# Distance bias of an attention layer: shifted on chip in five 0/1-weighted steps instead of through a skewed DMA

## The reference, cut to what the change touches

A full decoder layer: RMS norm, one input projection, sparse attention beside a gated MLP, an output projection, then a retrieval layer that gathers 16 experts for each of 8 heads and each token. The change touches the distance bias that is added to the attention scores, and the way in which the position rows `pe` of the compression reach SBUF.

## Time and profile before

| | before |
|---|---|
| median of 3 executions | 441.4 us (440.5 to 441.67) |
| the profiled execution | 441.54 us |
| its span, slowest core (core 7) | 439.7 us (cores: 432.6 to 439.7) |
| granted TensorE clock, mean of a core | 0.868 to 0.906 |
| PE / DVE / ACT / POOL busy on core 7 | 80% / 41% / 38% / 22% |
| DMA, mean over the span | 325 GB/s, 143.01 MB |
| chain that ended last | DMA 65%, PE 19%, DVE 10% |

### The profile page before, as it was taken

The page is one execution under the profiler, slowest core; times in us unless marked ns, Lnnn a source line. Parts: engine busy times, 40 slices in busy tenths (PEclk is TensorE's granted clock), DMA queues, the critical chain, the costliest instruction groups (busy, mean ns, idle before and its releaser), DMA issues.

```text
span 439.7 us, 7581 instructions; the slowest of 8 cores (432.6 to 439.7 us)
## 1 busy us (share of the span) xinstructions
PE 351.0 (80%) x3198; PEld 234.9 (53%) x3198; DVE 182.5 (41%) x389; ACT 168.0 (38%) x294; POOL 96.8 (22%) x92
## 2 busy tenths in 40 slices
PE   0485998979997989788647659998999878779675
PEld 0453786757876777262313227787666555556300
DVE  4972243469668786210101888997110000000100
ACT  3731212137445985100102016684556444445100
POOL 2100000009900000000000138544555333332000
PEclk9999899999998999867565657898999999999966
DMA  8999999999999999999999999999999999999992
GB/s 241 335 330 334 341 335 342 316 321 331 332 349 335 336 342 338 331 332 345 339 338 343 314 316 314 336 335 344 335 335 339 330 320 327 339 341 330 343 327 94
DMA packets 23047, 143.01 MB, mean 325 GB/s; under 512 B 4667, under 2 KB 5324, under 8 KB 6129
## 3 DMA queue, kind: packets, MB, share of 16 engines
q1 hardware_dynamic: 11996, 83.27, 55.9%
q0 software_dynamic: 9216, 58.64, 39.8%
q10 hardware_dynamic: 1802, 0.63, 0.8%
HBM read 150.72 MB, written 0.28 MB: 343 GB/s over the span
## 4 chain that ended last, share of the span: by engine, by line
DMA 65%; PE 19%; DVE 10%; SPq 2%; issue 2%; ACT 1%; POOL 1%; ACTq 0%; POOLq 0%; DVEq 0%
DMA ring<-in_tiles 42%; DMA slot<-in_peer_u,rows_once 15%; DMA slot<-in_peer_v,rows_moved 8%; PE bank L462 4%; PE bank L769 3%; PE bank L476 2%; DVE spread L1463 2%; PE bank L779 1%; PE bank L448 1%; SPq L417 1%; DVE ring_lo L1138 1%; PE bank L851 1%; PE bank L679 1%; PE bank L449 1%; PE bank L452 1%
## 5 line engine op out<-in xcount | busy, mean ns | idle before, releaser
L1068 ACT COPY rowsT<-bank 128x512 f32<-128x512 f32 x128 | 66.1, 601 | 46.8 <-PE bank L769 46.6
L769 PEld LDWEIGHTS bank<-consts,slot 128*128 128x128 f32 x512 | 58.9, 147 | 30.7 <-DMA slot<-in_peer_u,rows_once 21.0
L769 PE MATMUL bank<-consts,slot 128*128 128x128 f32 x512 | 65.9, 285 | 10.7 <-DMA slot<-in_peer_u,rows_once 10.3
L448 PE MATMUL bank<-h_hi,w_hi 128*128 128x256 f32 x128 | 38.2, 298 | 27.3 <-DVE ring_lo L1138 27.3
L903 ACT CAST w_hi<-ring 128x1024 fp32r<-128x1024 f32 x24 | 24.2, 1043 | 52.0 <-DMA ring<-in_tiles 50.6
L448 PEld LDWEIGHTS bank<-h_hi,w_hi 128*128 128x128 f32 x128 | 25.7, 201 | 33.4 <-DVE ring_lo L1138 18.0
L1552 DVE TENSOR_TENSOR acted<-acted,own_weight 128x32 f32<-128x32 f32 x32 | 5.3, 211 | 87.9 <-ACT acted L1082 87.9
L1619 POOL DMA_INDIRECT slot<-in_peer_u,rows_once x28 | 32.3, 1154 | 35.5 <-PE bank L769 11.9
L476 PE MATMUL bank<-ring,hnT 128*32 128x256 f32 x256 | 27.6, 590 | 15.6 <-DMA ring<-in_tiles 14.8
L449 PE MATMUL bank<-h_lo,w_hi 128*128 128x256 f32 x128 | 37.4, 292 | 0.0
L452 PE MATMUL bank<-h_hi,ring_lo 128*128 128x256 f32 x128 | 37.1, 290 | 0.0
(11 more groups left out here) (324 smaller groups left out, 542.2 us busy)
## 6 DMA issues: line engine op xcount, KB each, us to landing
ring<-in_tiles SPq DMA_DIRECT2D x76, 1024.0 KB, 30.6
xT<-in_xT SPq DMA_DIRECT2D x4, 512.0 KB, 7.6
small<-in_small SPq DMA_DIRECT2D x1, 922.0 KB, 23.7
bias<-bias_rows ACTq DMA_DIRECT2D x4, 128.0 KB, 14.9
slot<-in_peer_u,rows_once POOLq DMA_INDIRECT x28, 26.8
slot<-in_peer_v,rows_once POOLq DMA_INDIRECT x16, 28.6
slot<-in_peer_v,rows_moved POOLq DMA_INDIRECT x16, 34.8
out<-y_rows SPq DMA_DIRECT2D x1, 256.0 KB, 2.0
```

Of the source, the lines that this page charges most:

```text
L448: pe.matmul(dst, hi[:, at], h_hi[:, c], start=(c == 0), stop=False)
L769: mm = pe.transpose(bank[:, b, P * (c % 4):P * (c % 4 + 1)], slot[SLOT_OF[n]][:, P * c:P * (c + 1)], eye)
L1068: act.copy(rowsT[:, i % TURNED, 4 * b:4 * (b + 1)].rearrange("p c r -> p (c r)"), bank[:, b])\
```

```diff
@@ -42,6 +42,7 @@
 EPS = 1e-6
 NEG = -1e30
 SPAN = OWN + T
+SHIFTS = (16, 8, 4, 2, 1)
 
 
 K_TILES = [("k", i) for i in range(4)]
@@ -163,7 +164,7 @@
         slot = [sb(f"slot{s}", (last + s) % RING * wide, [P, D]) for s in range(RING)]
         id_row = sb("id_row", (RING + 3) * wide, [P, PICKS + HALF])
         x_keep = sb("x_keep", (RING + 4) * wide + 2 * K, [P, DC, OWN])
-        A = (RING + 5) * wide + 4 * HALF
+        A = (RING + 5) * wide + 8 * HALF
         consts = sb("consts", A, [P, CONST_N])
         small = sb("small", A + 5120, [P, SMALL_N])
         B = A + 5120 + 7680
@@ -217,7 +218,12 @@
         rs_own = sb("rs_own", H + 4 * K + 512, [P, QUARTERS, OWN])
         rs_token = sb("rs_token", H + 8 * K + 576, [P, 4])
         sgb = sb("sgb", H + K, [P, SG_HEADS, OWN])
-        rows_sb = sb("rows_sb", H + 2 * K, [HEADS, SPAN])
+        pe_rows = sb("pe_rows", H + 2 * K, [P, 2 * KV, PAIRS])
+        skew = [sb(f"skew{k}", at, [P, KV, T + OWN - 1 - 16 - 8 * k])
+                for k, at in enumerate((B + 4 * K, (RING + 4) * wide + 4 * K))]
+        part_at = sb("part_at", H + 10 * K, [P, 1], I32)
+        part_bits = sb("part_bits", H + 10 * K + 32, [P, len(SHIFTS)], I32)
+        bit = sb("bit", H + 10 * K + 64, [P, 2, len(SHIFTS)])
         qu_rows = sb("qu_rows", C, [P, D // 4])
         hid_rows = sb("hid_rows", G + 6 * K, [P, 2, P])
         hid = sb("hid", H + 3 * K + 256, [P, 2 * KV, NCMP])
@@ -309,6 +315,7 @@
         eye, ones = con("eye"), con("ones")
         own = slice(OWN_AT, T)
 
+        BIAS_BANK = 3
         SCORE_BANK = (1, 2, 5, 6)
         CMP_BANK = (0, 7)
         QUERY_BANK = (1, 2)
@@ -332,8 +339,8 @@
         h_ready, h_own_ready, h_hi_ready, h_split = sem("h_ready"), sem("h_own_ready"), sem("h_hi_ready"), sem("h_split")
         w_hi_ready, w_split, w_split_pool, w_hi_used = (sem(n) for n in ("w_hi_ready", "w_split", "w_split_pool", "w_hi_used"))
         keys_ready = sem("keys_ready")
-        bias_rows_done, bias_rows_out = sem("bias_rows_done"), sem("bias_rows_out")
-        bias_stored, bias_in, bias_ready = sem("bias_stored"), sem("bias_in"), sem("bias_ready")
+        part_set, bias_spread, bias_scaled, bias_shifted, bias_ready = (sem(n) for n in (
+            "part_set", "bias_spread", "bias_scaled", "bias_shifted", "bias_ready"))
         k_out, q_out, kq_squared, kq_summed, kq_ready = (sem(n) for n in (
             "k_out", "q_out", "kq_squared", "kq_summed", "kq_ready"))
         gates_done, gates_exp = sem("gates_done"), sem("gates_exp")
@@ -400,6 +407,13 @@
             at = P * (i % 2 if not first else 1 - i % 2)
             return slice(at, at + P)
 
+        def shift_step(k):
+
+            width = T + sum(SHIFTS[k + 1:])
+            src = bank[:, BIAS_BANK:BIAS_BANK + KV] if k == 0 else skew[1 - k % 2]
+            dst = bias if k == len(SHIFTS) - 1 else skew[k % 2]
+            return src[:, :, 0:width], src[:, :, SHIFTS[k]:SHIFTS[k] + width], dst[:, :, 0:width]
+
         block = ctx.enter_context(nc.Block())
 
         @block.sync
@@ -490,8 +504,14 @@
 
                 pe.wait_ge(small_in_s, 16)
                 pe.wait_ge(bucket_in, 16)
-                pe.matmul(bank[0:HEADS, 6, 0:SPAN], par("rel", BUCKETS + 1), con("bucket", BUCKETS + 1), start=True,
-                          stop=True).then_inc(bias_rows_done, 1)
+                pe.wait_ge(rs_token_ready, 1)
+                rel = par("rel", BUCKETS + 1)
+                for h in range(HEADS):
+                    g, r = divmod(h, REP)
+                    mm = pe.matmul(bank[OWN * r:OWN * (r + 1), BIAS_BANK + g, 0:SPAN],
+                                   rel[:, h:h + 1].broadcast_to([BUCKETS + 1, OWN]), con("bucket", BUCKETS + 1),
+                                   start=True, stop=True, skip_group_check=True)
+                mm.then_inc(bias_spread, 1)
 
                 pe.matmul(bank[:, 7, 0:T], ones[0:1], con("valid", 1), start=True, stop=True).then_inc(valid_spread, 1)
 
@@ -507,7 +527,7 @@
                 pe.wait_ge(heads_set, 2)
                 pe.wait_ge(kq_squared, 1)
 
-                pe.wait_ge(bias_rows_out, 1)
+                pe.wait_ge(bias_shifted, 1)
                 pe.wait_ge(rs_token_ready, 2)
                 for j in range(2):
                     mm = pe.matmul(bank[:, 5 + j], con("heads"), kq_sq[:, 512 * j:512 * (j + 1)], start=True, stop=True)
@@ -580,7 +600,7 @@
                               kT[half, g // 2].rearrange("p b s -> p (b s)"), start=True, stop=True).then_inc(scored, 1)
 
 
-            pe.wait_ge(act_rows_in, 32)
+            pe.wait_ge(zeroed, 4)
             pe.wait_ge(gates_exp, 1)
             pe.wait_ge(pair_out, 4)
             for i in range(8):
@@ -919,27 +939,33 @@
                 act.wait_ge(h_own_ready, j + 1)
                 act.wait_ge(x_kept, j + 1)
                 act.activation(xT[:, at], xT[:, at], ACT.Square).then_inc(x_squared, 1)
-            act.dma_start(kv_pair[:, :, P:P + PAIRS], pe_in).then_inc(act_rows_in, 16)
+            act.dma_start(pe_rows[:], pe_in).then_inc(act_rows_in, 16)
             act.dma_start(sgb[0:1].rearrange("p h t -> p (h t)"), sg_b).then_inc(act_rows_in, 16)
             take_hi_tiles(1, 2)
             root(rs_x[:])
             take_hi_tiles(2, 3)
-            act.wait_ge(bias_rows_done, 1)
-            act.copy(rows_sb[:], bank[0:HEADS, 6, 0:SPAN]).then_inc(bias_rows_out, 1)
-
-            act.wait_ge(bias_rows_out, 1)
-            act.dma_start(bias_rows, rows_sb[:]).then_inc(bias_stored, 16)
-            take_hi_tiles(3, 6)
+
+            def scale_bias(k):
+
+                if k == 0:
+                    act.wait_ge(bias_spread, 1)
+                else:
+                    act.wait_ge(bias_shifted, k)
+                here, _, dst = shift_step(k)
+                act.activation(dst, here, ACT.Copy, scale=bit[:, 1, k:k + 1]).then_inc(bias_scaled, 1)
+
+            scale_bias(0)
+            take_hi_tiles(3, 4)
+            scale_bias(1)
+            take_hi_tiles(4, 6)
             act.wait_ge(k_out, 4)
             act.activation(kq_sq[:, 0:4 * T], kT[:].rearrange("p a b s -> p (a b s)"), ACT.Square).then_inc(kq_squared, 1)
+            scale_bias(2)
             take_hi_tiles(6, 7)
-            act.wait_ge(bias_stored, 16)
-            for r in range(REP):
-                skewed = bass.AP(bias_rows.tensor, r * SPAN, [[1, OWN], [REP * SPAN, KV], [1, T]])
-                act.dma_start(bias[OWN * r:OWN * (r + 1)], skewed).then_inc(bias_in, 16)
-
+            scale_bias(3)
             take_hi_tiles(7, 8)
             root(kq_rs[:, 0:4 * T])
+            scale_bias(4)
             take_hi_tiles(8, 9)
 
 
@@ -1122,6 +1148,21 @@
             for e in range(2):
                 dve.memset(con("heads")[HD * e:HD * (e + 1), HD * e:HD * (e + 1)], 1.0).then_inc(heads_set, 1)
 
+            dve.wait_ge(part_set, 1)
+            for k, s in enumerate(SHIFTS):
+                ins = dve.tensor_scalar(part_bits[:, k:k + 1], part_at[:], s.bit_length() - 1, 1, ALU.logical_shift_right,
+                                        ALU.bitwise_and)
+            link(ins)
+            link(dve.tensor_copy(bit[:, 0], part_bits[:]))
+            dve.tensor_scalar(bit[:, 1], bit[:, 0], -1.0, 1.0, ALU.mult, ALU.add)
+
+            def shift_bias(k):
+
+                dve.wait_ge(bias_scaled, k + 1)
+                _, there, dst = shift_step(k)
+                dve.scalar_tensor_tensor(out=dst, in0=there, scalar=bit[:, 0, k:k + 1], in1=dst, op0=ALU.mult, op1=ALU.add)\
+                   .then_inc(bias_shifted, 1)
+
             dve.wait_ge(attn_g_in_s, 16)
 
             def take_lo(j):
@@ -1168,6 +1209,8 @@
             for i in range(1, 4):
                 take_tile_lo(2 * i + 2, 2 * i + 4)
                 keys_out(i)
+                if i >= 2:
+                    shift_bias(i - 2)
             dve.wait_ge(valid_spread, 1)
             dve.tensor_copy(con("valid"), bank[:, 7, 0:T]).then_inc(valid_out, 1)
 
@@ -1188,6 +1231,8 @@
                 if i < 3:
                     take_tile_lo(2 * i + 10, 2 * i + 12)
                 pairs_out(i)
+                if i < 3:
+                    shift_bias(i + 2)
                 if i == 1:
                     dve.wait_ge(kq_summed, 1)
                     variance(key_rs, bank[:, 5:7].rearrange("p a b -> p (a b)"), 1.0 / HD, EPS)
@@ -1217,7 +1262,7 @@
             dve.tensor_scalar(v_rows[:, 1], bank[:, 4], rs_token[:, 1:2], None, ALU.mult).then_inc(v_out, 1)
 
 
-            dve.wait_ge(bias_in, 16 * REP)
+            dve.wait_ge(bias_shifted, len(SHIFTS))
             dve.wait_ge(const_in_s, 16)
             dve.tensor_tensor(cmp_bias[:], bias[:, :, OWN_AT::-CMP_STRIDE], along(con("cmp_valid"), KV, NCMP), ALU.add)\
                .then_inc(bias_ready, 1)
@@ -1559,6 +1604,7 @@
         @block.gpsimd
         def _(pool):
 
+            pool.iota(part_at[:], [[1, 1]], base=0, channel_multiplier=1).then_inc(part_set, 1)
             pool.wait_ge(attn_g_in_s, 16)
```

(2 more changed lines are left out.)

## The result

| | before | changed |
|---|---|---|
| median (executions) | 440.9 us (10) | 437.83 us (10; 436.2 to 439.99) |
| ratio to before, 95% interval | | 0.9928 (0.9909 to 0.9946) |
| span of the profiled execution, slowest core | 439.7 us | 434.2 us |
| DMA packets; under 512 B | 23047; 4667 | 21543; 3585 |
| PE / DVE / ACT busy, slowest core | 351.0 / 182.5 / 168.0 us | 350.2 / 191.0 / 173.5 us |

The account below looks back on a forecast made before the run. The prediction took the kernel to be DMA-bound where the change acts, with added engine work off the path. Sum: 441.4 - 1.6 (bytes) - 1.5 (small pieces) + 0.3 (not passed on) = 438.6 us, range 436.4 to 440.8.

Parts of the forecast that it names:

- What bounds it: Where the change acts: DMA, 335 to 342 GB/s without a gap, transfers issued 34.57 and at least 23.61 us before landing.
- Removed bytes: DMA queue: four reads of 128 KB and a store of 18 KB go, 0.53 MB at about 341 GB/s, 1.6 us.
- The small, unaligned pieces of the skewed reads: Two slices holding the reads: rate falls to 316 and 321 GB/s against 342, costing 0.8 and 0.7 us.
- Position rows in larger pieces: Load of the position rows: larger pieces may give 0.2 us, inside the bound from the small queue.
- the starting value: Time of the kernel before, from which the forecast sum starts: 441.4 us.
- The upper bound: Small DMA queue: its whole engine time, 0.8% of 439.7 us or 3.5 us, bounds the gain from above.
- The added work is free: 16 matmuls, five ACT steps (about 1.05 us each), five DVE steps (about 1.24 us): under the queue's depth, none on path.
- the 1.6 to 6.5 us that had been allowed: 16 added matmuls at 0.41 us: 6.5 us one after the other, about 1.6 us if four 32-column quarters run together.
- TensorE was to resume 2 to 7 us later: Ahead of tile k3: ACT waits for the matmuls, so TensorE resumes 2 to 7 us later there.
- TensorE can be late by some 20 us: Crossing between weight tiles: TensorE can be late by some 20 us before DMA runs dry.
- The other side: Late tiles k3 and ckv delay freeing buffers; DMA runs dry once, some 6 us more, 444 us; chance of slower 0.07.
- 0.3 us that the gathers and the clock don't pass on: Whole-kernel sum: 0.3 us added back for the part of the saving that gathers and clock don't pass on.

## Why the prediction was right, and which of its terms were mis-sized

The cause of the gain of 3.2 us (440.9 to 437.8 us) is less time in the DMA queue, and it has two parts. The first is the bias traffic, a store of 18 KB and four skewed reads of 128 KB: with all of it put back beside everything that the change adds, the kernel took 439.77 us (ratio to before 0.9974), so it is worth 2.0 us, give or take 1.0. The second is the position rows, 64 KB loaded in pieces of 512 bytes in place of 64: with these alone changed in the kernel before, it took 439.75 us (0.9971), so they are worth 1.3 us (0.6 to 1.9). That the two add up to 3.3 us is no proof of its own, as it only restates that those two kernels took the same time. A third run measures the first part another way: the changed kernel with the old position rows took 438.52 us (0.9955), so the rest of the change is worth 2.0 us (1.1 to 2.9).

- *What bounds it: DMA without a gap, and transfers that are 24 to 35 us under way.* Right. The last weight tile landed at 262.2 us before, 257.9 us after, 260.4 us with the traffic back, 260.6 us with the position rows alone changed, and 259.5 us with these alone undone. These are medians of the cores whose chain goes through that tile (7, 7, 7, 6 and 8 of 8), in one profiled execution each, and cores of one execution lie up to 5 us apart. The gain is there already when the weights end, and it follows what was taken from the queue.
- *Removed bytes: 0.53 MB, 1.6 us.* It fits, though no run has the bytes alone: the whole bias traffic measured 2.0 us, and 0.52 MB read from another place in DRAM, in aligned pieces of 2 KB and without ACT's copy and wait for a store, cost the changed kernel 2.5 us (1.1 to 3.8; 0.9984 against 0.9928).
- *The small, unaligned pieces of the skewed reads: another 1.5 us.* This term was most likely too large. Bytes and pieces would have been 3.1 us, and both together measured 2.0, with 3.1 just past its uncertainty; that leaves 0.4 us for the pieces. The aligned pieces of 2 KB came out no cheaper: the skewed reads with their store took 0.4 us less than those (between 1.7 less and 0.8 more). The step that failed was to read the size of the dip from two slices of one core (316 and 321 GB/s over 22 us) and to add all of it. Over the eight cores the mean from 77 to 99 us was 320 GB/s before and 321 with the traffic put back, and without the traffic it was 332 in the changed kernel, not 338 or more. So the dip is real, but only about 12 GB/s of it went with the reads, 0.8 us of the 22.
- *Position rows in larger pieces: 0.2 us, left out of the sum.* Too small by a factor of six: 1.3 us. The bytes stay the same and 1024 pieces of 64 bytes become 128 of 512 bytes; with them goes a copy on POOL of 0.3 us. Between 11 and 44 us, around the issue of that transfer, the eight cores had mean rates of 335 to 337 GB/s in each of the six measured kernels that load these rows contiguously, and of 328 in both that scatter them. Over 33 us that is 0.8 us, inside the interval of what the clock measured. The Trainium skill (DMA: Bandwidth & Descriptors, Specifications) gives 512 B as the least transfer for line rate. This agrees with the runs here: in 64 byte pieces the rows cost 1.3 us more than in 512 byte pieces, when 64 KB at 341 GB/s would need 0.2 us in all.
- *The two errors cancelled, and that is luck.* By the medians the term for the pieces was some 1.1 us too large, and the sum had nothing for the position rows, which are worth 1.3 us; nothing in the prediction tied the two together. The saving of 2.8 us that was forecast against 3.2 measured is therefore better than its terms; of the 0.8 us by which 438.6 missed 437.8, 0.5 is the starting value (441.4, a median of three, against 440.9 of ten). The upper bound, the small queue's engine time of 0.8% or 3.5 us, held: it fell to 0.1%, by 3.1 us.
- *The added work is free.* Right, within 0.9 us. With all of it and the old traffic, the kernel took as long as without it (0.9974 against 0.9971 with the position rows changed in both, 0.1 us apart). The 16 matmuls took 2.1 us, inside the 1.6 to 6.5 us that had been allowed. Those two figures rested on a misreading, as the row of 408 ns is one of two passes and the one matmul was busy for 0.7 us; by the starts of its passes, 0.24 us apart, 16 in a row would have taken about 8 us, as an estimate. The steps took 1.3 us on DVE and 1.2 us on ACT, five of each. TensorE was to resume 2 to 7 us later; the work behind the matmuls came 1.7 us later, a little less than that, counted on each core from its first bias matmul, and the last weight tile landed earlier, not later.
- *TensorE can be late by some 20 us.* Right for the first gap, and too broad for what comes behind it. With the matmuls eight times over, TensorE was 25 us late, DMA ran dry then (109 GB/s at 77 to 88 us on the slowest core), and the kernel took 452.0 us. With the matmuls four times over it was 10 us late, and in the one profiled execution nothing ran dry at once. Six cores went on at full clock: two of them dipped to 301 and 318 GB/s at 132 to 143 us, their last tiles landed at 257.1 to 263.6 us (256.3 to 261.1 in the changed kernel, on the cores compared above) and their spans were 428.6 to 436.9 us. Two cores stayed at a clock of 0.81, fell to 146 and 177 GB/s at 132 to 143 us, and had spans of 440.8 and 444.4 us. The clock alone doesn't do that: without the lateness, cores with a mean clock of 0.78 to 0.82 ended in 428 to 436 us. The depth of the queue at one place says how late an engine may be once; whether it catches up depends on how idle it is behind, and TensorE was 92% busy between 44 and 165 us before and 95% after (means of the eight cores).
- *The other side: DMA runs dry and the time is 444 us.* It didn't happen at 1.7 us of lateness. It can happen: the runs with late matmuls show that mechanism, at six times the disturbance and more.
- *0.3 us that the gathers and the clock don't pass on.* No loss shows: in the two profiled executions the last weight tile landed 4.3 us earlier, and the median span of a core is 4.2 us shorter (436.7 and 432.5 us). Two executions can't tell 0.3 us from nothing.

## What to carry to other kernels

Where the DMA queue has no gap, look at the share of engine time of a side queue beside its bytes: here it fell from 0.8% to 0.1% of the span, 3.1 us, and 3.2 were measured, where the bytes alone said 1.6. It is a coarse measure: for the four changes of one thing at a time it said 0.9, 2.6, 1.8 and 0.4 us, and the clock 1.3, 2.0, 2.5 and 1.2. Look at the count of packets under 512 B as well, as a 64 KB table scattered in 64 byte pieces cost 1.3 us, which one copy of 0.3 us on POOL took away. Read a dip in the rate over all the cores and against the same stretch without the transfer, not from two slices of one core. In this kernel work moved from DMA to engines was free at a lateness of 1.7 us under a queue 24 us deep or deeper; 10 us was already too much for cores at a clock of 0.81.

## What the runs showed of the hardware that was not expected

- While the repeated spreading matmuls ran (33 rows, 32 columns each), the granted clock fell to 0.50 (1.2 GHz) although TensorE was busy in all of 11.00 of 11.00 us, and one pass went from 400 to 684 ns. The 16 of the change itself are through before that (404 ns each).
- Pairs of cores can run on at a granted clock of 0.81 while the others have 1.00. In the profiled execution with the matmuls four times over these were cores 4 and 5, at 0.80 to 0.81 from 77 to 209 us, beside cores 6 and 7, which had 1.00 between 88 and 132 us. It isn't bound to the repeated matmuls: the kernel before had cores 0 and 1 at means of 0.798 and 0.805 in one execution. The Trainium skill (TensorE: Matmul & The Clock Gate, Part 1) describes a current limiter that takes a whole die to 13/16, which is 0.81. The number agrees with these traces, the extent doesn't: here it was one pair out of a die.
- In a kernel bound by DMA such a pair cost nothing by itself. Cores with a mean clock of 0.78 to 0.82 had spans of 428 to 436 us in the executions without a late TensorE. With TensorE 10 us late, the pair of the profiled execution had 440.8 and 444.4 us, and the other six cores 436.9 at most.
